# Latent attention heads: shared rotary key part rotated once, keys scaled by GpSimd and evicted by VectorE, transposes two tiles behind

**Profiler page.** One profiled execution on the slowest core, in us unless ns is written; L12 is line 12 of the kernel. 1 busy time (PEld: TensorE's weight loads), 2 busy tenths in 40 slices (PEclk: granted clock), 3 DMA queues, 4 the chain that ended last, 5 costly groups with the idle time before them and its releaser, 6 DMA issues.

```text
span 3509.0 us, 36793 instructions
## 1 busy us (share of the span) xinstructions
PE 3242.2 (92%) x14026; PEld 2462.4 (70%) x14026; DVE 1841.2 (52%) x3008; ACT 969.7 (28%) x1810; POOL 900.7 (26%) x566
## 2 busy tenths in 40 slices
PE   7999999877789998989999999998998999799988
PEld 3577788555557886668887788887867887465457
DVE  1499993467664447871331544444233416766661
ACT  2320111366651003560101100001213212655450
POOL 0133233000002324653332433332233342200002
PEclk9999999999999999999999999999999899898799
DMA  8012233100001111112332111112111110000011
GB/s 211 13 45 66 90 99 96 72 18 7 19 19 49 50 35 43 37 54 97 98 136 87 41 49 48 48 48 102 60 55 62 60 48 27 1 1 13 0 58 75
DMA packets 185861, 196.37 MB, mean 56 GB/s; under 512 B 12257, under 2 KB 152029, under 8 KB 184029
## 3 DMA queue, kind: packets, MB, share of 16 engines
q1 hardware_dynamic: 170669, 142.08, 13.7%
q10 hardware_dynamic: 15024, 51.98, 4.0%
HBM read 153.15 MB, written 40.89 MB: 55 GB/s over the span
## 4 chain that ended last, share of the span: by engine, by line
PE 68%; DVE 10%; issue 9%; POOL 4%; ACT 4%; DMA 2%; DVEq 2%; ACTq 1%; POOLq 1%; SPq 0%
PE psum L629 65%; DVE arena L1689 3%; PE psum L633 3%; DVE rounded L1689 2%; DVE arena L1692 2%; DVE arena L1846 2%; POOL stat L1174 1%; POOL arena L1228 1%; ACT arena L1300 1%; DMA arena<-z_d 1%; POOL rounded L1185 1%; DVE arena L1834 1%; POOL arena L1245 1%; ACTq L1306 0%; DVEq L1842 0%
## 5 line engine op out<-in xcount | busy, mean ns | idle before, releaser
L629 PE MATMUL psum<-rounded,rounded 128*128 128x512 f32 (+2 forms) x9504 | 2214.7, 393 | 106.4 <-DVE rounded L1689 84.8
L629 PEld LDWEIGHTS psum<-rounded,rounded 128*128 128x128 f32 x9504 | 1799.5, 190 | 514.0 <-issue 95.9
L629 PE MATMUL psum<-arena 128*128 128x512 f32 (+15 forms) x2450 | 779.0, 487 | 56.8 <-ACT arena L1300 40.7
L1183 POOL CAST rounded<-arena 128x1024 fp32r<-128x1024 f32 (+1 forms) x190 | 206.4, 1087 | 1717.8 <-DMA arena<-in_w_in 815.4
L629 PEld LDWEIGHTS psum<-arena 128*128 128x128 f32 (+4 forms) x2450 | 399.7, 202 | 321.0 <-issue 277.8
L1300 ACT ACTIVATE arena<-psum 128x512 f32<-128x512 f32 (+9 forms) x572 | 310.1, 568 | 863.0 <-PE psum L629 711.8
L1185 POOL TENSOR_TENSOR rounded<-arena,rounded 128x1024 fp32r<-128x1024 f32 (+1 forms) x190 | 465.3, 2449 | 28.2 <-issue 1.3
L633 PE MATMUL psum<-ident,arena 128*128 128x128 f32 (+1 forms) x1816 | 284.7, 301 | 86.6 <-DVE arena L1689 30.3
L633 PEld LDWEIGHTS psum<-ident,arena 128*128 128x128 f32 (+1 forms) x1816 | 234.1, 154 | 156.9 <-issue 51.6
L1689 DVE TENSOR_TENSOR arena<-arena,psum 128x512 f32<-128x512 f32 (+1 forms) x176 | 125.8, 733 | 354.9 <-PE psum L629 335.3
L1689 DVE TENSOR_TENSOR rounded<-arena,rounded 128x1024 fp32r<-128x1024 f32 (+1 forms) x132 | 198.6, 1536 | 210.0 <-ACT rounded L1303 209.4
(11 more groups left out here) (137 smaller groups left out, 1487.4 us busy)
## 6 DMA issues: line engine op xcount, KB each, us to landing
arena<-in_w_in SPq DMA_DIRECT2D x84, 512.0 KB, 3.7
arena<-in_w_ffn_up SPq DMA_DIRECT2D x44, 512.0 KB, 3.8
arena<-in_w_ffn_down SPq DMA_DIRECT2D x22, 512.0 KB, 3.6
z_d<-arena ACTq DMA_DIRECT2D x32, 256.0 KB, 3.0
gate_d<-arena ACTq DMA_DIRECT2D x16, 512.0 KB, 3.8
arena<-in_w_ssm_out SPq DMA_DIRECT2D x16, 512.0 KB, 4.2
arena<-z_d SPq DMA_DIRECT2D x8, 1024.0 KB, 4.8
arena<-gate_d ACTq DMA_DIRECT2D x16, 512.0 KB, 3.5
```

Source lines behind the costliest of these rows:

```text
L629: return pe.matmul(out, lhsT, rhs, start=start, stop=stop)
L1183: pool.tensor_copy(high_part, raw)
```

**Starting point.**

| what | before |
|---|---|
| time, median of 3 (range) | 3510.32 us (3502.98 to 3512.49) |
| the profiled execution's own time; its span | 3510.73 us; 3509.0 us |
| busy over the span: TensorE, VectorE, ScalarE, GpSimd | 92%, 52%, 28%, 26% |
| the stage: first uq matmul to first matmul of the attention sweep | 2969.95 to 3050.80 us |
| stretch 2983 to 3034 us of it (51 us): TensorE, VectorE, ScalarE, GpSimd busy | 40.18, 42.60, 33.76, 18.89 us |
| TensorE for one tile: the matmuls; the transposes of one side | 4.54 us; 1.08 us |
| ScalarE in the stage: eviction of four transposed heads, 96x512 | 0.676 us (mean) |
| GpSimd: power of 128x8; tensor by tensor, 128x1024 f32, in the state-space stage | 1.674 us; 1.898 us (means) |
| VectorE: 2 rotary-gain operations of 128x256, nothing on GpSimd beside them (2906.51 us) | 0.76 us |
| VectorE idle between the sums of the differential heads and 2893.33 us | 62.28 us, ended by GpSimd's power |

**Reference program.**

```python
def mla_branch(cq, ckv, kr, pos, q_norm_g, kv_norm_g, w_uq, w_ukv, qn_g, kn_g):
    b, s, _ = cq.shape
    q = (rms_norm(cq, q_norm_g) @ w_uq).reshape(b, s, MLA_HEADS, MLA_QK)
    kv = (rms_norm(ckv, kv_norm_g) @ w_ukv).reshape(b, s, MLA_HEADS, MLA_NOPE + MLA_V)
    k_nope, v = kv[..., :MLA_NOPE], kv[..., MLA_NOPE:]
    k_rope = jnp.broadcast_to(kr.reshape(b, s, 1, MLA_ROPE), (b, s, MLA_HEADS, MLA_ROPE))
    k = jnp.concatenate([k_nope, k_rope], axis=-1)
    q = rms_norm(q, qn_g)
    k = rms_norm(k, kn_g)
    q = jnp.concatenate([q[..., :MLA_NOPE], rope(q[..., MLA_NOPE:], pos)], axis=-1)
    k = jnp.concatenate([k[..., :MLA_NOPE], rope(k[..., MLA_NOPE:], pos)], axis=-1)
    ...
```

**Modification.** The shared rotary part is scaled by its gain and rotated once for all tokens, ahead of the stage, into a tile of its own, and the mean of its squares is kept apart. In the stage ScalarE spreads the rotated part over the heads and squares only the 64 plain columns; VectorE sums those and adds the shared mean; GpSimd multiplies the 768 key columns by the result of its power; VectorE scales and rotates the queries alone, and evicts the transposed keys, which ScalarE did. Transposes run two tiles behind the matmuls, and query and key tiles have three buffers.

```diff
--- before.py
+++ after.py
@@ -356,6 +356,7 @@
         heads_ready = sem("heads_ready")
         sq_ready = sem("sq_ready")
         sq_made = sem("sq_made")
+        keys_scaled = sem("keys_scaled")
         maximum4 = sem("maximum4")
         stack_high = sem("stack_high")
         stack_ready = sem("stack_ready")
@@ -454,7 +455,8 @@
         qTm, kTm = at(0, MLAH, S), at(16, MLAH, S)
         cqT, ckv2T = at(41, 2, S), at(43, S)
         wuq, wukv = at(44, 2, 768), at(45.5, D)
-        qtok, ktok = [at(46.5, 768), at(48, 768)], [at(47.25, 768), at(11.25, 768)]
+        qtok, ktok = [[at(off, 768) for off in offs] for offs in ((46.5, 48, 8), (47.25, 11.25, 8.75))]
+        krot, kr_mean = dtbuf[:, :, 1, :], stat[:, 226:234]
         htmp = at(48.75, 256)
         probs2 = [at(off, S) for off in (47, 48, 8, 9, 10, 11)] + [at(off, S) for off in range(8)]
         pT2 = [at(41, 4, 512), at(43, 8, 512)]
@@ -489,8 +491,8 @@
         chain("dd", 98, 128)
         chain("mqm", 16, 32)
         for i in range(TT):
-            chain(("mq", i), 16 * (i % 2), 8)
-            chain(("mk", i), 16 * (i % 2) + 8, 8)
+            chain(("mq", i), 16 * (i % 4), 8)
+            chain(("mk", i), 16 * (i % 4) + 8, 8)
         for j in range(2):
             chain(("sub", j), 48 + 16 * j, 16)
 
@@ -1008,7 +1010,7 @@
             for k in range(3):
                 for half in range(2):
                     pe.wait_ge(*written(("cqT", k, half)))
-            for tt in range(TT + 1):
+            for tt in range(TT + 2):
                 if tt < TT:
                     here = slice(tt * P, (tt + 1) * P)
                     out = bank(("uq", tt), 2)
@@ -1024,18 +1026,18 @@
                     for lo, hi in chunks(D):
                         last = mm(out[:, lo:hi], ckv2T[:, here], wukv[:, lo:hi])
                     last.then_inc(full(("ukv", tt)), 1)
-                if tt == 0:
+                if tt < 2:
                     continue
 
-                for key, src, n in (("qTm", qtok, 2 * tt - 2), ("kTm", ktok, 2 * tt - 1)):
-                    pe.wait_ge(heads_ready, 4 + n)
+                for key, src, ready, count in (("qTm", qtok, heads_ready, 2 + tt), ("kTm", ktok, keys_scaled, tt - 1)):
+                    pe.wait_ge(ready, count)
                     for half in range(2):
-                        out = bank((key, tt - 1, half))
-                        pe.wait_ge(*vacated((key, tt - 1, half)))
+                        out = bank((key, tt - 2, half))
+                        pe.wait_ge(*vacated((key, tt - 2, half)))
                         for m in range(4):
                             h = 4 * half + m
-                            last = tr(out[0:MQK, m * P:(m + 1) * P], src[(tt - 1) % 2][:, h * MQK:(h + 1) * MQK])
-                        last.then_inc(full((key, tt - 1, half)), 1)
+                            last = tr(out[0:MQK, m * P:(m + 1) * P], src[(tt - 2) % 3][:, h * MQK:(h + 1) * MQK])
+                        last.then_inc(full((key, tt - 2, half)), 1)
             end_phase(pe)
             pe.wait_ge(phase_done, 4 * 9)
 
@@ -1283,6 +1285,9 @@
             end_phase(pool)
             for tt in range(TT):
                 power(("mq", tt), ("mk", tt))
+                pool.drain()
+                kh = ktok[tt % 3].rearrange("p (h c) -> p h c", c=MQK)
+                pool.tensor_tensor(out=kh, in0=kh, in1=bc(stat_of(("mk", tt)), MQK), op=ALU.mult).then_inc(keys_scaled, 1)
             end_phase(pool)
             pool.wait_ge(phase_done, 4 * 9)
             split_weights(*[(("o2", 0), k) for k in (0, 2)])
@@ -1608,33 +1613,32 @@
                 for half in range(2):
                     dst = cqT[:, k, :] if k < 2 else ckv2T
                     copy(dst[:, half * 512:half * 512 + 512], ("cqT", k, half), scale=cols[:, 1, 40 + k:41 + k])
-            for tt in range(TT + 1):
+            for tt in range(TT + 2):
                 if tt < TT:
 
-                    if tt >= 2:
-                        act.wait_ge(*completed(("qTm", tt - 2, 1)))
+                    if tt >= 3:
+                        act.wait_ge(*completed(("qTm", tt - 3, 1)))
                     act.wait_ge(*completed(("uq", tt)))
                     src = psum_of(("uq", tt))[:, 0:768]
-                    act.activation(qtok[tt % 2], src, ACT.Copy)
+                    act.activation(qtok[tt % 3], src, ACT.Copy)
                     act.drain()
                     act.activation(src, src, ACT.Square).then_inc(sq_made, 1)
-                    if tt >= 2:
-                        act.wait_ge(*completed(("kTm", tt - 2, 1)))
+                    if tt >= 3:
+                        act.wait_ge(*completed(("kTm", tt - 3, 1)))
+                    kh = ktok[tt % 3].rearrange("p (h c) -> p h c", c=MQK)
+                    act.activation(kh[:, :, 64:96], bc(krot[:, tt, :], MLAH, 1), ACT.Copy)
                     act.wait_ge(*completed(("ukv", tt)))
                     src = psum_of(("ukv", tt)).rearrange("p (h c) -> p h c", c=128)
-                    kh = ktok[tt % 2].rearrange("p (h c) -> p h c", c=MQK)
+                    act.activation(kh[:, :, 0:64], src[:, :, 0:64], ACT.Copy)
                     act.activation(vM[:, tt, :].rearrange("p (h c) -> p h c", c=64), src[:, :, 64:128], ACT.Copy)
-                    act.activation(kh[:, :, 64:96], bc(pA[:, tt, 384:416], MLAH, 1), ACT.Copy)
-                    act.activation(kh[:, :, 0:64], src[:, :, 0:64], ACT.Copy)
                     act.drain()
-                    act.activation(src[:, :, 0:96], kh, ACT.Square).then_inc(sq_made, 1)
-                if tt == 0:
+                    act.activation(src[:, :, 0:64], src[:, :, 0:64], ACT.Square).then_inc(sq_made, 1)
+                if tt < 2:
                     continue
-                for n, (key, dst) in enumerate((("qTm", qTm), ("kTm", kTm))):
-                    for half in range(2):
-                        name = (key, tt - 1, half)
-                        copy(dst[0:MQK, 4 * half:4 * half + 4, (tt - 1) * P:tt * P], name,
-                             psum_of(name)[0:MQK, :].rearrange("p (a b) -> p a b", b=P), scale=head_gain[0:MQK, n:n + 1])
+                for half in range(2):
+                    name = ("qTm", tt - 2, half)
+                    copy(qTm[0:MQK, 4 * half:4 * half + 4, (tt - 2) * P:(tt - 1) * P], name,
+                         psum_of(name)[0:MQK, :].rearrange("p (a b) -> p a b", b=P), scale=head_gain[0:MQK, 0:1])
             end_phase(act)
             act.wait_ge(phase_done, 4 * 9)
 
@@ -2121,6 +2125,21 @@
             dve.wait_ge(*rooted("cc"))
             tt_(pA[:, :, 0:256], pA[:, :, 0:256], bc(cc[:, 0:TT], 256), ALU.mult)
             tt_(pA[:, :, 256:384], pA[:, :, 256:384], bc(cc[:, TT:2 * TT], 128), ALU.mult).then_inc(heads_ready, 1)
+            kr = pA[:, :, 384:416]
+            squares = dsq[:, 0:256].rearrange("p (a b) -> p a b", b=ROPE)
+            tt_(squares, kr, kr, ALU.mult)
+            tt_(krot, kr, bc(r_kn[:, NOPE:MQK], TT, 1), ALU.mult)
+            dve.drain()
+            dve.reduce_sum(kr_mean, squares, axis=AX.X)
+            dve.drain()
+            dve.tensor_scalar(kr_mean, kr_mean, 1.0 / MQK, EPS, ALU.mult, ALU.add)
+            kr2, turned = [x.rearrange("p t (a c) -> p t a c", a=2) for x in (krot, squares)]
+            tt_(turned, kr2, bc(sinb, 2, 2), ALU.mult)
+            tt_(kr2, kr2, bc(cosb, 2, 2), ALU.mult)
+            dve.drain()
+            tt_(kr2[:, :, 0, :], kr2[:, :, 0, :], turned[:, :, 1, :], ALU.subtract)
+            tt_(kr2[:, :, 1, :], kr2[:, :, 1, :], turned[:, :, 0, :], ALU.add)
+            dve.drain()
 
             def rotate(x, tt, n, tmp):
 
@@ -2176,27 +2195,36 @@
 
 
             def head_squares(tt):
-                for n, (key, name, w) in enumerate((("mq", ("uq", tt), MQK), ("mk", ("ukv", tt), 128))):
-                    squares = psum_of(name)[:, 0:MLAH * w].rearrange("p (h c) -> p h c", c=w)[:, :, 0:MQK]
+                for n, (key, name, w, part) in enumerate((("mq", ("uq", tt), MQK, MQK), ("mk", ("ukv", tt), 128, NOPE))):
+                    squares = psum_of(name)[:, 0:MLAH * w].rearrange("p (h c) -> p h c", c=w)[:, :, 0:part]
                     dve.wait_ge(sq_made, 2 * tt + n + 1)
                     dve.reduce_sum(stat_of((key, tt)), squares, axis=AX.X).then_inc(empty(name), 1)
                     dve.drain()
-                    mean((key, tt), MQK)
-
-            head_squares(0)
-            for tt in range(TT):
-                sides = (("mq", qtok[tt % 2], r_qn), ("mk", ktok[tt % 2], r_kn))
-                for key, x, gain in sides:
-                    xh = heads(x, MLAH)
-                    dve.wait_ge(*rooted((key, tt)))
-                    tt_(xh, xh, bc(stat_of((key, tt)), MQK), ALU.mult)
+                    if key == "mq":
+                        mean((key, tt), MQK)
+                    else:
+                        v = stat_of((key, tt))
```

(22 more changed lines are left out.)

**After the run.** Run time stayed within half a per cent, down by 0.48%.

The changed kernel takes 3493.98 us (median of 6 runs, 3484.80 to 3497.55) against 3510.23 us of the kernel before (6 runs, 3502.98 to 3514.24). The ratio is 0.9952 with a 95% interval of 0.9936 to 0.9967, so it is 16.3 us faster, and by that interval at least 11.6.

A forecast was written before the change was run, and what follows sets the result against it. VectorE was taken to set the pace: 8.88 - 2.95 - 0.3 - 0.6 + 1.35 = 6.4 us a tile, plus 1.3 us stall, near 7.7; 8 x 1.15 = 9 us gained, so 3501 us, range 3494 to 3509.

The forecast's parts named there:

- the first two tiles: Start of the stage: they cost no more, since they fill all eight banks without a wait.
- the term for the stall: Queries' rotation on VectorE: GpSimd's new multiply, estimated at 1.4 us, falls into it and stalls VectorE 1.3 us a tile.
- the prediction's own sum: VectorE's time per tile before the stall: 8.88 - 2.95 - 0.3 - 0.6 + 1.35 = 6.4 us.
- The kind of the stall: In the stage, VectorE's operations with both inputs in SBUF stand still while GpSimd streams; 1.3 us of stall.
- the stage that was forecast: The whole stage, 80.85 us before, ends about 9 us earlier; nothing after it changes.
- The bound without the stall: In the stage, without the stall TensorE's 6.7 us a tile would bound, and the gain would be near 15 us.
- The preparation of the shared part: Ahead of the stage: some 3 us, free because VectorE later waits 62 us for GpSimd.
- VectorE stands still while GpSimd streams: VectorE's operations with both inputs in SBUF: two took 3.64 us beside a GpSimd operation, 0.76 us without one.

**Why the prediction was wrong in size and right in direction.**

- **The main cause of the gain.** VectorE's work on one tile set the stage's pace, and the change cut it from 8.88 to 6.52 us a tile, down to where TensorE is busy 34.81 of 37.4 us. Eight times this difference is 18.9 us, and the stage became 19.4 us shorter (80.85 to 61.48 us); the kernel's 16.3 us agree within their interval. In the trace the gain is spread less evenly: 8.3 us lie in the first two intervals between query sums, where VectorE evicts nothing yet, 11.8 us in the next five, and the two ends give 0.7 us back. So a good part comes from the first two tiles, of which the prediction said only that they cost no more. It took both halves: the order alone (transposes two tiles behind, both sides still on VectorE) left the stage at 78.78 us, the relief alone (transposes one tile behind) at 75.29 us, since there VectorE waits 0.83 us a tile for GpSimd's power and the multiply holds its rotation for 1.28 us. The granted clock of TensorE is not the cause: tiles of the kernel before took 8.88 us in a stretch at 0.83 of the 2.4 GHz level and 8.87 us in one at 1.00.
- **The step that failed** was the term for the stall: 1.3 us a tile, because GpSimd's new multiply would fall into the queries' rotation, hence 7.7 us a tile and 9 us of gain. In the changed kernel it cost the rotation nothing: its pairs of operations kept their 0.76 and 0.49 us. GpSimd works through two powers first, 3.23 us from the queries' mean on, and by then VectorE has rotated but for the last pair: the multiply from 2996.97 to 2998.50 us lies beside evictions from PSUM, which took 1.40 us for two. The margin is thin: the pair of 0.76 us had ended 0.36 us before. With this one term at zero the prediction's own sum gives 6.4 us a tile, and 6.52 was measured. The start of the multiply could have been laid against the end of the rotation, both from rows of before (two powers of 1.67 us each); the prediction only assumed the meeting.
- **The kind of the stall was right.** With the evictions put before the rotation, and nothing else moved, the multiply did meet the rotation: two operations took 1.89 instead of 0.76 us and a tile 7.44 us, against the 7.7 that were forecast. That this stage took 72.78 us, 8.1 us less than before and nearly the stage that was forecast, is partly luck: 6.65 of the 11.3 us that it lost against the changed kernel came at its end, mostly from two waits of 2.89 us for the transposes. The Trainium skill says in "SBUF — State Buffer", section "Who interferes with whom", that a VectorE instruction with two inputs in SBUF contends with a GpSimd instruction that reads SBUF, and one with at most one such input does not, outside the modes that use two ports. The traces agree for the two kinds that matter here: 1.89 us for the first, an unchanged 1.40 us for evictions, whose data come from PSUM.
- **The bound without the stall**, given as TensorE's 6.7 us a tile and near 15 us of gain, was right in kind and low in size. By its own figures eight tiles at 8.88 - 6.70 us are 17.4 us, of which it let near 15 stand. With both sides' transposes in one stretch they take 1.91 us instead of 2 x 1.08, TensorE's tiles followed 6.05 us apart where it did not wait, and the gain was 19.4 us in the stage.
- **The preparation of the shared part** was forecast at 3 us and free. It took 5.8 us, two operations of it held beside GpSimd operations (2.61 and 1.05 us), and was free: VectorE waited 20.33 us for ScalarE right behind it, against 25.61 before, and later 63.13 us for GpSimd.
- **The parts.** With the keys' multiply on VectorE instead of GpSimd the stage took 5.8 us more (67.30 us), which the kernel's own time did not resolve (3494.17 against 3493.98 us). Leaving the keys' evictions on ScalarE cost nothing that can be told (61.92 us).

**What to carry to other kernels.**

When work goes to GpSimd beside a busy VectorE, ask when it will run, not only how long: lay its start, from what GpSimd's queue has ahead of it, against VectorE's operations of that moment, and let it meet those that read PSUM. In one kernel the same multiply cost nothing or 1.13 us a tile, by the order of two blocks on VectorE. Look at the loop's end too: the same reordering lost more behind the last sum (6.65 us) than before it (4.65 us). And where a loop is held by one engine, test the two halves of a change (less work, deeper order) apart before crediting either: here each brought a fraction of what both did.

**What the runs showed of the hardware that was not expected.**

GpSimd's power does not hold VectorE as its multiply does. In the tile shown of the whole change the two powers run from 2993.58 to 2996.81 us, and in that time VectorE's operations with two SBUF inputs take 0.95, 0.42 and 0.76 us, their lengths without it. The same page of the Trainium skill, "SBUF — State Buffer", section "Who interferes with whom", has the shared ports held for the whole instruction; for these powers, which read 8 values a partition and take 1.6 us, the trace differs, and for the multiply of 768 it agrees. The kernel before shows the same: beside two powers from 3004.63 to 3007.86 us VectorE scaled the queries in 0.96 us, as long as it took for the keys with GpSimd idle. So the prediction's words that VectorE stands still while GpSimd streams hold for the multiply and not for the power.

A small operation of VectorE with one input in SBUF was held as well. In the changed kernel's second tile the mean of 128x8 took 0.98 us beside the multiply, up to its end, and with the keys' multiply on VectorE the same mean took 0.17 us. Timeline of the changed kernel, then of that other one:

```profile
2973.57 1.47 POOL L1290 TENSOR_TENSOR arena<-arena,stat 128x768 f32<-128x768 f32 x1 [0.16 <-issue]
...
2974.09 0.98 DVE L1701 TENSOR_SCALAR stat<-stat 128x8 f32<-128x8 f32 x1
```

```profile
2983.41 0.17 DVE L1698 TENSOR_SCALAR stat<-stat 128x8 f32<-128x8 f32 x1
```

So one input in SBUF does not by itself keep an operation clear of GpSimd. Whether this one ran in a mode that uses two ports is not shown.
